# A two-layer recurrent decoder step: the eight gate chunks of each layer as three products of split operands

## The chip, the cores and the metric

The kernel runs on one core of a Trainium2 chip. The metric is the device time of one execution in microseconds (us). Three executions of the kernel before took 351.13, 352.21 and 356.64 us; the median, 352.21 us, is the time before.

## The reference, cut to what matters

One inference step of two layers. Each layer normalises its input, projects it with `w_in`, runs four groups of heads side by side (S5, HGRN2, GLA, RetNet), multiplies their outputs by SiLU of a gate that the same projection gives, and projects the result back with `w_out`.

```
h = rmsnorm(x, p['norm_w'])
proj = jnp.einsum('bld,dn->bln', h, p['w_in']).astype(f32)
(s5_u, s5_z, hg_q, hg_f, hg_i, hg_z, gla_q, gla_k, gla_v, gla_lr, gla_z,
 ret_q, ret_k, ret_v, ret_z) = jnp.split(proj, offs, axis=-1)
...
mix = jnp.concatenate([y_s5 * silu(s5_z), y_hg * silu(hg_z),
                       y_gla * silu(gla_z), y_ret * silu(ret_z)], axis=-1)
out = jnp.einsum('bln,nd->bld', mix, p['w_out'].astype(f32))
return x + out.astype(x.dtype), (s5_re, s5_im, hg_new, gla_new, ret_new)
```

There are 256 prompt positions and 8 samples, so 264 columns in every product; the model width is 1024, and everything is float32.

## The kernel before, in words

Activations lie with the width on the 128 partitions: `x`, `h` and `zs` are 8 tiles (KT) of 128x264. The input projection is cut into 25 chunks (NCH) of 128 output rows. Chunks 0 to 16 are the inputs of the four head groups (16 of them full products, one a narrow low-rank one), chunks 17 (NP) to 24 are the eight gates. A full chunk is eight float32 matmuls of 128x128 weights by 128x264 activations that add up in one PSUM bank (`product`, L477, matmul at L490); the profile shows two records for each. Three banks are used in turn, and a bank is free again when ScalarE has copied it out: `evac` for chunks 0 to 16, `silu` (L946) for the gates, which writes `zs`.

Weights come by DMA from SyncE's queue into a ring of 12 slots of 256 KB, two slots a chunk (`chunk`, L397). A slot is loaded again when TensorE has finished the half chunk that read it (`half_used`), so the loads run six chunks ahead. Other loads and stores lie between them on the same queue, in the order written out in the block of SyncE, and each waits for its own condition there.

Between the chunks TensorE does the work of the heads, in an order written out by hand: among the gates `ret_scores` after chunk 17, `s5_turn` and `s5_response` after 18, `s5_inputs` (L557) after 19; chunks 20, 21 and 22 follow without a break; then `s5_outputs` and `gated_outputs` twice (L570 to L679), chunk 23, `ret_outputs`, `sample_outputs`, the gate of the S5 group (`glu_gate`, L725), `ret_means` and chunk 24. After chunk 24 come the head norms and the output projection.

VectorE works in an order written out by hand too. From chunk 14 on it is: `rotary`, `diagonal`, `carry` (the block states), `s5_chunk_angles`, `ret_decay` (waits for `ret_scores`), `s5_within` (waits for `s5_response`), `s5_scan` (waits for `s5_inputs`; its end releases `s5_outputs`), `sample_states`, `s5_gelu` (waits for the second `s5_outputs`), and the gathering of the outputs. ScalarE copies chunks out, and among the gates it also does `s5_relay` (24 small copies), two sines and `s5_turned` (four copies that `s5_inputs` waits for).

The output projection `project_out` treats its last six tiles otherwise: each weight tile W and the activation A are split into a high part (rounded to the format float32r) and the rest, and the product is taken as three float32r products, high by high, high by low and low by high (L764). ScalarE writes the high part (`high_part`, L851, and `high_operand`, L857), VectorE the low part by a subtraction (`low_part`, L1475, and `low_operand`, L1470). Three of these tiles get their parts by DMA from GpSimd's queue instead (`split_weights`, L1637, adds the weights onto the negated high part). Then `residual` (L1480) adds the product to `x`.

## Time and profile before

| | |
|---|---|
| executions | 351.13, 352.21, 356.64 us |
| profiled execution | 353.67 us |
| its span, first to last instruction | 351.8 us |
| TensorE's mean granted clock | 0.99 of full speed |
| busy: TensorE, weight loads, VectorE, ScalarE, GpSimd | 94%, 80%, 67%, 34%, 12% of the span |
| layer 0's chunks 17 to 24 | 93.27 to about 151.3 us of the span |
| layer 1's chunks 17 to 24 | 258.26 to about 314.6 us of the span |

Times in views of the trace count from the start of the span. The profiled execution lies 1.46 us above the median of the three, and 1.87 us of it lie outside the span. Matmul records overlap, since matmuls are pipelined; the chain of work gives the time from one step to the next, and that is what a matmul costs. Two executions differ by up to 5.5 us here, so a change of under 2% (7 us) isn't told from none.

### The profile page before, as it was taken

What the parts mean: (1) busy time and instruction counts of PE and PEld (TensorE: products, weight loads), DVE (VectorE), ACT (ScalarE), POOL (GpSimd) and SP (SyncE); (2) the same over time, 40 slices, a digit from 0 to 9 for tenths busy, and PEclk for the clock granted to TensorE, in tenths of its full rate; (3) what the DMA queues carried; (4) which work ended last, traced back from release to release, by engine and by line L of the source; (5) the groups of instructions that cost most, each with busy time, mean ns of one, the idle gap of its engine ahead of it and who ended that gap; (6) DMA issues with size and microseconds to landing.
All of it is one profiled execution on the core that took longest, in us unless ns stands there. A gap on an engine that the chain in (4) does not pass through costs nothing.

```text
span 351.8 us, 6392 instructions
## 1 busy us (share of the span) xinstructions
PE 330.3 (94%) x2546; PEld 280.9 (80%) x2546; DVE 236.1 (67%) x501; ACT 121.0 (34%) x262; POOL 43.4 (12%) x81
## 2 busy tenths in 40 slices
PE   7899998889999999989979999999999999989991
PEld 6688876667889898869967888887888989877990
DVE  2574499986628978485749727596644897686454
ACT  4243001150691003583412620115177010566321
POOL 4018530006000000250000000000600000120000
PEclk9999999999999999899999999999999999999997
DMA  8977622232531500799915472322262242476503
GB/s 281 380 258 229 241 95 86 61 109 72 163 111 61 180 2 2 240 199 273 351 39 159 141 268 91 119 80 102 92 182 64 102 136 66 124 192 120 184 1 123
DMA packets 28013, 50.85 MB, mean 145 GB/s; under 512 B 6288, under 2 KB 6864, under 8 KB 27984
## 3 DMA queue, kind: packets, MB, share of 16 engines
q1 hardware_dynamic: 25968, 44.06, 37.9%
q0 software_dynamic: 1728, 6.29, 7.5%
q8 instruction: 20, 0.33, 0.4%
q10 hardware_dynamic: 288, 0.09, 0.1%
q14 instruction: 9, 0.07, 0.1%
HBM read 46.80 MB, written 3.64 MB: 143 GB/s over the span
## 4 chain that ended last, share of the span: by engine, by line
PE 75%; DVE 13%; POOL 4%; ACT 4%; issue 2%; DMA 1%; DVEq 0%; POOLq 0%; ACTq 0%
PE pr L490 41%; PE pr L764 10%; DVE att L1327 2%; PE wk L557 2%; DVE h L1059 2%; PE wk L679 2%; PE wk L504 2%; PE wk L725 2%; POOL lev L1577 2%; PE wk L602 1%; POOL lev L1579 1%; PE wk L570 1%; DMA x<-in_xt 1%; PE wk L671 1%; PE wk L617 1%
## 5 line engine op out<-in xcount | busy, mean ns | idle before, releaser
L490 PE MATMUL pr<-h,wring 128*128 128x264 f32 x768 | 178.9, 389 | 3.2 <-DVE h L1059 3.2
L490 PEld LDWEIGHTS pr<-h,wring 128*128 128x128 f32 x768 | 143.3, 190 | 30.0 <-issue 5.9
L764 PE MATMUL pr<-a_hi,w_hi 128*128 128x264 f32 x96 | 27.6, 288 | 0.0
L764 PE MATMUL pr<-a_lo,w_hi 128*128 128x264 f32 x96 | 27.2, 283 | 0.0
L764 PE MATMUL pr<-a_hi,w_lo 128*128 128x264 f32 x96 | 27.2, 283 | 0.0
L877 ACT ACTIVATE v<-pr 128x264 f32<-128x264 f32 x12 | 4.7, 388 | 48.2 <-PE pr L490 48.2
L865 ACT ACTIVATE h<-x 128x264 f32<-128x264 f32 x24 | 9.5, 420 | 32.8 <-DVE x L1480 30.7
L948 ACT ACTIVATE zs<-pr 128x264 f32<-128x264 f32 x16 | 6.0, 384 | 41.7 <-PE pr L490 41.7
L1327 DVE COPY_PREDICATED att<-masks,wk 128x512 f32<-128x512 int32 x20 | 17.6, 950 | 1.0
L764 PEld LDWEIGHTS pr<-a_lo,w_hi 128*128 128x128 f32 x96 | 18.1, 188 | 0.1
L764 PEld LDWEIGHTS pr<-a_hi,w_hi 128*128 128x128 f32 x96 | 18.1, 188 | 0.1
L764 PEld LDWEIGHTS pr<-a_hi,w_lo 128*128 128x128 f32 x96 | 18.0, 188 | 0.0
L1633 POOL DMA_DIRECT2D w_hi<-in_w_out x6 | 3.6, 611 | 105.9 <-PE wk L691 105.9
L602 PEld LDWEIGHTS wk<-qe,k 64*128 64x128 f32 x160 | 10.5, 187 | 7.6 <-DVE qe L1316 5.2
L1480 DVE TENSOR_TENSOR x<-x,pr 128x264 f32<-128x264 f32 x16 | 6.9, 429 | 14.5 <-PE pr L764 12.6
L1611 POOL COPY f<-eb 128x24 f32<-128x24 f32 x2 | 0.4, 204 | 127.2 <-DVE kd L1366 92.5
L602 PE MATMUL wk<-qe,k 64*128 64x64 f32 x160 | 12.2, 270 | 3.9 <-DVE qe L1316 3.9
L490 PE MATMUL pr<-zs,wring 128*128 128x264 f32 x64 | 15.1, 389 | 0.6 <-DVE zs L1464 0.6
L1059 DVE SCALAR_TENSOR_TENSOR h<-x,parm,u 128x264 f32<-128x264 f32 x24 | 10.0, 488 | 7.3 <-ACT u L844 7.3
L1226 DVE COPY tmat<-wk 32x128 f32<-32x128 f32 (+3 forms) x16 | 7.7, 483 | 10.4 <-PE wk L546 9.9
L490 PEld LDWEIGHTS pr<-zs,wring 128*128 128x128 f32 x64 | 12.0, 190 | 3.4 <-DVE zs L1464 1.4
L959 ACT ACTIVATE ub<-u 32x128 f32<-32x128 f32 x32 | 13.7, 429 | 0.8
(281 smaller groups left out, 539.6 us busy)
## 6 DMA issues: line engine op xcount, KB each, us to landing
wring<-in_w_in SPq DMA_DIRECT2D x100, 256.0 KB, 3.0
wring<-in_w_out SPq DMA_DIRECT2D x20, 256.0 KB, 3.7
w_hi<-in_w_out POOLq DMA_DIRECT2D x6, 512.0 KB, 4.3
w_lo<-in_w_out POOLq DMA_DIRECT2D x6, 512.0 KB, 7.8
x<-in_xt SPq DMA_DIRECT2D x2, 528.0 KB, 4.7
out_y<-h SPq DMA_DIRECT2D x4, 264.0 KB, 2.0
s5m_t<-in_s5m SPq DMA_DIRECT2D x2, 512.0 KB, 4.4
ss<-in_hg_in SPq DMA_DIRECT2D x2, 512.0 KB, 4.0
```

Of the source, the lines that this page charges most:

```text
L490: mm = nc.tensor.matmul(ring_bank(layer, i)[:, 0:TT], wring[:, slot, n, :], act_in[:, k, :], start=(k == 0), stop=(k == KT - 1))
L504: mm = nc.tensor.matmul(wk[:, 0, 0:TT], ones_d[:, :], h[:, k, :], start=(k == 0), stop=(k == KT - 1))
L557: mm = nc.tensor.matmul(wk[:, 2 * n + s // 4, a:a + NS + SC], gtr[:, n, s, :], ub[:, s, 0:NS + SC], start=True, stop=True)
L602: nc.tensor.matmul(wk[:, 2 * (n % 2) + r, a:a + 64], k3[rows, t, S], right[rows, t, T, :], start=True, stop=True)
L679: mm = nc.tensor.matmul(wk[rows, kind, TP * t + BL * b:TP * t + BL * b + BL], st, q, start=False, stop=(t == 1 and b == NB - 1), skip_grou ...
L725: mm = nc.tensor.matmul(wk[:, m, 0:TT], wg[:, k, m, :], yg[:, k, :], start=(k == 0), stop=(k == 1))
L764: mm = nc.tensor.matmul(ring_bank(layer, i)[:, 0:TT], w[:, j % WSLOTS, n, :], a[:, k, :], start=(k == 0 and p == 0), stop=(k == KT - 1 and ...
L865: step(fn(h[:, k, :], x[:, k, :], ACT.Square), sq_ready)
L959: step(fn(dst, src[:, :, :, 3 - q], ACT.Copy))
L1059: step(stt(out=h[:, k, :], in0=x[:, k, :], scalar=par(weights + k), in1=rstd, op0=ALU.mult, op1=ALU.mult), signal)
L1226: step(cp(qrt(tmat, q)[:, 4 * half:4 * half + 4, 32 * (3 - q):P], src))
L1327: step(nc.vector.copy_predicated(out[:, :, part], mk, data[:, :, part]), lvl_used if g else None)
```

## The change

Chunks 17 to 24 of both layers are taken as three float32r products of split operands, as the last tiles of the output projection are already.

- The high part of a chunk's weights is written by ScalarE into a new ring `p_hi` of four half chunks (`high_chunk`); the call for chunk i+2 stands right behind the copying out of chunk i. The low part is written by VectorE over the weights themselves in the weight ring (`low_chunk`), at places written into its order.
- The input `h` is split into `h_hi`, which lies in the place of `x`, and `h_lo`, which lies in a new tile `sq`. ScalarE does the high part (`high_input`), VectorE the low part (`low_input`, between `diagonal` and `carry`).
- Since `x` is overwritten, layer 1's `x` is first copied to DRAM (`x_kept`) by two DMAs on SyncE's queue, behind the weights of chunks 2 and 4. In both layers `x` is loaded back by two DMAs after chunk 24, and `residual` waits for them.
- To make room, the weight ring has 10 slots instead of 12, the squares of the norm go to `sq`, the gates go to `h` instead of `zs`, and `qk` goes to the end of `qm`.
- `s5_relay` on ScalarE is cut into two halves: one at its old place, the other behind the gate of chunk 17.

The diff, without most of its unchanged lines and without most of the renaming of `zs` to `h` and of the squares to `sq`:

```
-RING = 12
+RING = 10
+HRING = 4
+FIRST = 17
+AHEAD = HRING // 2
-zs = sb("zs", KT, TT)
+p_hi = sb("p_hi", HRING, KH, P, dt=F32R)
+sq = sb("sq", KT, TT)
-qk = zs[:, 3:6, :]
+qk = flat_qm[:, 1280:2048].rearrange("p (a t) -> p a t", a=3)
+p_lo = over("p_lo", wring, RING, KH, P)
+h_hi = over("h_hi", x, KT, TT)
+h_lo = over("h_lo", sq, KT, TT)
+x_kept = nc.dram_tensor("x_kept", [P, KT, TT], F32, kind="Internal").ap()
...
+def part_at(layer, i, half):
+    return 2 * (layer * (NCH - FIRST) + i - FIRST) + half
+def chunk_slot(layer, i, half):
+    return (layer * 2 * RCH + 2 * i + half) % RING
...
+            if layer and i in (2, 4):
+                n = i // 2 - 1
+                sp.wait_ge(out_used, (layer - 1) * KT + KH * n + KH)
+                part = slice(KH * n, KH * n + KH)
+                sp.dma_start(x_kept[:, part, :], x[:, part, :]).then_inc(x_out, 16)
...
+            if i == 4:
+                sp.wait_ge(proj_done, layer * NCH + NCH)
+                if layer:
+                    sp.wait_ge(x_out, 32 * layer)
+                for n in range(2):
+                    part = slice(KH * n, KH * n + KH)
+                    sp.dma_start(x[:, part, :], (x_kept if layer else xt)[:, part, :]).then_inc(x_back[n], 16)
...
-                mm = nc.tensor.matmul(ring_bank(layer, i)[:, 0:TT], wring[:, slot, n, :], act_in[:, k, :],
+                mm = nc.tensor.matmul(ring_bank(layer, i)[:, 0:TT], wring[:, slot, n, :], h[:, k, :],
+    def product_of_parts(layer, i):
+        ring_free(pe, layer, i)
+        for half in range(2):
+            slot = use[0] % RING
+            use[0] += 1
+            at = part_at(layer, i, half)
+            pe.wait_ge(plo_ready, at + 1)
+            if i == FIRST:
+                pe.wait_ge(hlo_ready, layer * 2 + half + 1)
+            for n in range(KH):
+                k = KH * half + n
+                for p, (w, a) in enumerate(((p_hi[:, at % HRING, n, :], h_hi), (p_hi[:, at % HRING, n, :], h_lo),
+                                            (p_lo[:, slot, n, :], h_hi))):
+                    mm = nc.tensor.matmul(ring_bank(layer, i)[:, 0:TT], w, a[:, k, :],
+                                          start=(k == 0 and p == 0), stop=(k == KT - 1 and p == 2))
+            mm.then_inc(proj_done if half else half_done, 1)
...
     def project(layer, i):
-        product(layer, i, proj_done, 2 * layer if i == 0 else None)
+        if i < FIRST:
+            product(layer, i, proj_done, 2 * layer if i == 0 else None)
+        else:
+            product_of_parts(layer, i)
...
-            step(fn(a_hi[:, part, :], zs[:, part, :], ACT.Copy), ahi_ready)
+            step(fn(a_hi[:, part, :], h[:, part, :], ACT.Copy), ahi_ready)
+    def high_chunk(layer, i):
+        for half in range(2):
+            slot = chunk_slot(layer, i, half)
+            act.wait_ge(w_in_sem[slot], 16 * ((layer * 2 * RCH + 2 * i + half) // RING + 1))
+            at = part_at(layer, i, half)
+            if at >= HRING:
+                before, last = (layer, i - AHEAD) if i - AHEAD >= FIRST else (layer - 1, NCH - AHEAD + i - FIRST)
+                if half == 0:
+                    act.wait_ge(half_done, before * (NCH + KT) + last + 1)
+                else:
+                    act.wait_ge(proj_done, before * NCH + last + 1)
+            step(fn(p_hi[:, at % HRING, :, :], wring[:, slot, :, :], ACT.Copy), phi_ready)
+    def next_high(layer, i):
+        if FIRST <= i + AHEAD < NCH:
+            high_chunk(layer, i + AHEAD)
+    def high_input(layer):
+        for half in range(2):
+            act.wait_ge(h_ready, layer * KT + KH * half + KH)
+            if layer:
+                act.wait_ge(x_out, 32 * layer)
+            part = slice(KH * half, KH * half + KH)
+            step(fn(h_hi[:, part, :], h[:, part, :], ACT.Copy), hhi_ready)
...
                 act.wait_ge(x_in[2 * k // KT], 16)
             if n:
                 act.wait_ge(out_used, (n - 1) * KT + k + 1)
-            step(fn(h[:, k, :], x[:, k, :], ACT.Square), sq_ready)
+            step(fn(sq[:, k, :], x[:, k, :], ACT.Square), sq_ready)
             if n and PLAIN <= k < KT - WSLOTS // 2:
                 for j in (2 * (k - PLAIN) + WSLOTS, 2 * (k - PLAIN) + WSLOTS + 1):
                     high_part(n - 1, j)
...
         act.wait_ge(proj_done, layer * NCH + i + 1)
         m = dst.shape[0]
         step(fn(dst, ring_bank(layer, i)[0:m, 0:TT], ACT.Copy, scale=scale), chunk_evac)
+        next_high(layer, i)
     def sines(s, c):
         step(fn(s[:, :, :], s[:, :, :], ACT.Sin, scale=TWO_PI))
...
     def silu(layer, i):
         act.wait_ge(proj_done, layer * NCH + i + 1)
-        step(fn(zs[:, i - NP, :], ring_bank(layer, i)[:, 0:TT], ACT.Silu), chunk_evac)
-    def s5_relay(layer):
+        step(fn(h[:, i - NP, :], ring_bank(layer, i)[:, 0:TT], ACT.Silu), chunk_evac)
+        next_high(layer, i)
+    def s5_relay(layer, groups):
         settle()
         if layer:
             act.wait_ge(y_done, layer * 2)
-        for a in range(4):
+        for a in groups:
             src = qrt(u, a)[:, :, 0:TP].rearrange("p t (k j) -> p t k j", j=SL)
             for q in range(4):
                 dst = qrt(ub, q)[:, :, NS:NS + SC].rearrange("p (t s) k -> p t s k", t=2)[:, :, a, :]
...
         evac(layer, C_GV0, v[:, 2, :])
         evac(layer, C_GV1, v[:, 3, :])
         turned(layer, 0, vt[:, :, 0:2, :])
+        high_input(layer)
         evac(layer, C_RQ, r2[:, 0, :])
         turned(layer, 1, vt[:, :, 2:4, :])
         evac(layer, C_RK, r2[:, 1, :])
...
         use_silu()
         turned(layer, 4, vt[:, :, 4:6, :])
         evac(layer, C_U1, u[:, 1, :])
-        s5_relay(layer)
+        s5_relay(layer, range(0, 2))
         turned(layer, 5, krt[:, :, :])
         for i in range(NP, NCH):
             if i == NCH - 2:
...
                 step(fn(glu[:, :, :], wk[:, 0:2, 0:TT], ACT.Tanh, scale=0.5), glu_tanh)
                 negated_high(layer)
             silu(layer, i)
+            if i == NP:
+                s5_relay(layer, range(2, 4))
             if i == NP + 1:
                 act.wait_ge(angles_ready, layer + 1)
                 sines(sinc, cosc)
...
         m = m4[:, :, :].rearrange("p s k -> p (s k)")
         step(nc.vector.tensor_tensor_scan(sv[1], m, sv[0], 0.0, ALU.mult, ALU.add))
         step(nc.vector.tensor_tensor_scan(sv[3], m, sv[2], 0.0, ALU.mult, ALU.add))
+        low_chunk(layer, NP + 5)
         settle()
         step(tt(t[0], t[1], co, ALU.mult))
         step(tt(t[2], t[3], sn, ALU.mult))
...
         step(tt(w_lo[:, j % WSLOTS, :, :], wring[:, ring_slot(layer, j), :, :],
                 w_hi[:, j % WSLOTS, :, :].bitcast(F32), ALU.subtract), wlo_ready)
+    def low_chunk(layer, i):
+        for half in range(2):
+            slot, at = chunk_slot(layer, i, half), part_at(layer, i, half)
+            dve.wait_ge(phi_ready, at + 1)
+            step(tt(p_lo[:, slot, :, :], wring[:, slot, :, :], p_hi[:, at % HRING, :, :].bitcast(F32), ALU.subtract), plo_ready)
+    def low_input(layer):
+        for half in range(2):
+            dve.wait_ge(hhi_ready, layer * 2 + half + 1)
+            part = slice(KH * half, KH * half + KH)
+            step(tt(h_lo[:, part, :], h[:, part, :], h_hi[:, part, :].bitcast(F32), ALU.subtract), hlo_ready)
     def residual(layer, m):
+        if m % KH == 0:
+            dve.wait_ge(x_back[m // KH], 16 * (layer + 1))
         dve.wait_ge(out_done, layer * KT + m + 1)
         step(tt(x[:, m, :], x[:, m, :], ring_bank(layer, NCH + 8 + m)[:, 0:TT], ALU.add), out_used)
     def sum_squares(layer, m):
         dve.wait_ge(sq_ready, (layer + 1) * KT + m + 1)
         settle()
-        step(tt(h[:, 0, :], h[:, 0, :], h[:, m, :], ALU.add), sum_ready if m == KT - 2 else None)
+        step(tt(sq[:, 0, :], sq[:, 0, :], sq[:, m, :], ALU.add), sum_ready if m == KT - 2 else None)
     step(nc.vector.memset(ones_d[:, :], 1.0 / D), zero_ready)
     step(nc.vector.memset(sr[:, :, 0:1], 0.0))
...
                 s5_b(layer, n - 3)
         rotary(layer)
         diagonal(layer)
+        low_input(layer)
         carry(layer)
         s5_chunk_angles(layer)
+        low_chunk(layer, NP)
+        low_chunk(layer, NP + 1)
         ret_decay(layer)
+        low_chunk(layer, NP + 2)
         s5_within(layer)
+        low_chunk(layer, NP + 3)
+        low_chunk(layer, NP + 4)
         s5_scan(layer)
+        low_chunk(layer, NP + 6)
         sample_states(layer)
         s5_gelu(layer)
+        low_chunk(layer, NP + 7)
         gather_outputs(layer, 0)
         s5_gelu_end(layer)
         s5_back(layer, (0, 1))
```

## Rows read from the trace of the kernel before

**Rows 1.** The page: busy time and share of the span of each engine.

```profile
PE 330.3 (94%) x2546; PEld 280.9 (80%) x2546; DVE 236.1 (67%) x501; ACT 121.0 (34%) x262; POOL 43.4 (12%) x81
```

**Rows 2.** The chain of work in order of time: start us, us, engine, what.

```profile
93.27 3.56 PE pr L490 x16
...
109.48 3.52 PE wk L557 x32
113.00 10.73 PE pr L490 x48
123.73 0.42 PE wk L570 x2
...
134.70 3.76 PE pr L490 x16
...
151.30 0.39 ACT zs L948
...
162.72 17.44 PE pr L764 x144
...
258.26 3.56 PE pr L490 x16
```

**Rows 3.** VectorE in order of time: start us, us, instruction, [idle before, releaser].

```profile
85.41 0.36 DVE L1352 COPY s<-wk 128x192 f32<-128x192 f32 x1 [2.71 <-PE wk L636]
...
93.29 0.69 DVE L1139 TENSOR_TENSOR cosc<-lev 128x512 f32<-128x512 f32 x1
98.39 1.23 DVE L1371 TENSOR_TENSOR gates<-wk,cs 128x1024 f32<-128x1024 f32 x1 [4.41 <-PE wk L657]
...
105.77 4.08 DVE L1226 COPY tmat<-wk 32x128 f32<-32x128 f32 x8 [4.96 <-PE wk L546]
109.89 2.19 DVE L1229 SCALAR_TENSOR_TENSOR tmat<-cs,parm,tmat 128x128 f32<-128x128 f32 x8
113.04 0.69 DVE L1243 TENSOR_TENSOR lev<-wk,cosc 128x512 f32<-128x512 f32 x1 [0.96 <-PE wk L557]
...
118.29 1.20 DVE L1258 TENSOR_TENSOR_SCAN lev<-lev 128x512 f32<-128x512 f32 x1
...
122.98 0.68 DVE L1269 TENSOR_TENSOR si<-lev 128x504 f32<-128x504 f32 x1
...
142.98 0.16 DVE L1399 COPY v<-wk 64x8 f32<-64x8 f32 x1 [2.33 <-PE wk L714]
...
158.00 2.49 DVE L1470 TENSOR_TENSOR a_lo<-zs,a_hi 128x1056 fp32r<-128x1056 f32 x2
...
167.12 1.29 DVE L1475 TENSOR_TENSOR w_lo<-wring,w_hi 128x512 fp32r<-128x512 f32 x2 [0.48 <-ACT w_hi L851]
```

**Rows 4.** ScalarE in order of time: columns as in rows 3.

```profile
71.62 0.39 ACT L877 ACTIVATE ke<-pr 128x264 f32<-128x264 f32 x1 [2.96 <-PE pr L490]
...
104.01 2.04 ACT L943 ACTIVATE qm<-wk 128x512 f32<-128x512 f32 x4
...
156.84 1.07 ACT L857 ACTIVATE a_hi<-zs 128x1056 fp32r<-128x1056 f32 x1
...
166.47 1.14 ACT L851 ACTIVATE w_hi<-wring 128x512 fp32r<-128x512 f32 x2
```

**Rows 5.** Stretches of 1 us: busy us of PE, PEld, DVE, ACT, POOL; granted clock; DMA share; GB/s.

```profile
144.00:145.00 1.00, 1.00 (x3) 0.80 (x3) 0.96 (x2) 0.00 (x0) 0.00 (x0) 0.50 0.86 299
...
182.00:183.00 1.00, 0.00 (x0) 0.00 (x0) 0.26 (x1) 0.68 (x2) 0.00 (x0) 1.00 0.00 0
...
308.00:309.00 1.00, 0.90 (x4) 0.83 (x5) 0.91 (x8) 0.00 (x0) 0.00 (x0) 1.00 1.05 385
...
348.00:349.00 1.00, 0.00 (x0) 0.00 (x0) 1.00 (x4) 0.00 (x0) 0.00 (x0) 0.63 0.94 355
```

**Rows 6.** DMA issues: transfer, queue, count, KB each, median us from issue to landing.

```profile
w_lo<-in_w_out POOLq DMA_DIRECT2D x3, 512.0 KB, 9.3
...
x<-in_xt SPq DMA_DIRECT2D x2, 528.0 KB, 4.7
```

18 lines of the change are left out of this document (10 added, 8 removed).

## The prediction

> **What bounds the kernel now.** The busy times come first [rows 1]: TensorE 94%, VectorE 67%, ScalarE 34%. That makes TensorE the first suspect, but it is a mean over stages with different limits, so the chain of work is read next, over the gate chunks of layer 0 [rows 2]. From 93.27 to 151.3 us the chain stays on TensorE: each step starts where the one before ends, and nothing else stands between. Chunks 20 to 22 run from 113.00 to 123.73, then `s5_outputs` starts at once. So today every 0.1 us taken from a gate chunk looks like 0.1 us won. The third view, VectorE in order of time, says how much room lies beside that [rows 3]. What the reader is to see there is one date: the last operation that `s5_outputs` waits for (`si`, L1269) runs from 122.98 to 123.66, and `s5_outputs` starts at 123.73. VectorE is ready 0.07 us before TensorE asks. From the end of `s5_response` (105.77) on, VectorE's own chain of `s5_within` and `s5_scan` is as long as TensorE's: 105.77 to 123.66, with 0.96 us of idle time in it. The two engines are tied there, in layer 1 too, where the pattern starts at 258.26 instead of 93.27 [rows 2].
>
> **The change part by part.**
>
> *The product.* A float32 gate chunk costs 10.73 / 3 = 3.58 us, from chunks 20 to 22 [rows 2]. Three passes with operands of the same shapes and formats cost 17.44 / 6 = 2.91 us, from the six split tiles of the output projection [rows 2]. That is 0.67 us less for each of 16 chunks, 10.7 us at most. A chunk that follows another kind of work takes 3.76 us to its successor (chunk 23) [rows 2], 0.19 us more; I let the new one have this surplus too (3.10). A page of the Trainium skill, "FP8 and Floating Point Precision", section "TensorE Precision Notes", counts a true float32 product as four passes through the array. By that three passes should cost 3/4 of 3.58, which is 2.68 us, and the sum below would come out 0.5 us a layer lower; the rows have 2.91, and the sum goes by them.
>
> *The splitting.* VectorE gets 16 half chunks and two half inputs a layer. A pair of half chunks takes 1.29 us, say 1.3 with its waits, the two half inputs 2.49 us [rows 3]: 8 × 1.3 + 2.5 = 12.9 us. ScalarE gets 8 pairs of 1.14 us and two halves of 1.07 us [rows 4]: 11.3 us. These are durations of the same operations on the same shapes. What counts is where each stands in its engine's fixed order:
>
> - `high_input`, 2.1 us on ScalarE, stands ahead of the copy at 71.62, before which ScalarE is idle for 2.96 us [rows 4]. Hidden; without that room it would cost TensorE nothing until a bank is late.
> - `low_input`, 2.5 us, stands ahead of `carry`, before which VectorE is idle for 2.71 us [rows 3]. It just fits: 0 to 0.3 us.
> - Chunk 17. Its low part stands behind `s5_chunk_angles`, which ends at 93.29 + 0.69 = 93.98 [rows 3]. The first half is ready at about 94.7. TensorE would have begun at 93.27 and now begins 1.4 us later, ends 0.8 us later than before (1.4 − 0.67), and has made that up to 0.1 us when chunk 18 ends. `ret_decay`'s idle time of 4.41 us takes the low part of 18, and the 4.96 us ahead of `s5_within` that of 19 [rows 3]. So `s5_response` ends when it did, near 105.8, and the two gains of chunks 17 and 18 have gone into the late start.
> - ScalarE ahead of `s5_inputs`. Four pairs of high parts (17 to 20), 4.6 us, come ahead of `s5_turned`, which ended at 104.01 + 2.04 = 106.05 [rows 4]; it ends by 110.6 at the latest. `s5_inputs` started at 109.48 and could start at 108.9 [rows 2]; so it starts up to 1.1 us late and ends at 113.0 to 114.1. This doesn't decide, because of the next point.
> - The tied stretch. `s5_within` ends at 109.89 + 2.19 = 112.08 [rows 3]. Then come the low parts of 20 and 21, 2.6 us: `s5_scan` starts at 114.7 instead of 113.04. It lasted 123.66 − 113.04 = 10.62 us, and now holds the low part of chunk 22 too, 1.3 us, behind the scans. Its `si` ends at 114.7 + 10.6 + 1.3 = 126.6, and `s5_outputs` starts at 126.7 instead of 123.73: 3.0 us later. The 2.0 us that chunks 20 to 22 save are lost in two waits: chunk 22 can't begin before its first low half, near 121.9 (the scans end at 119.49, plus 1.7 us, plus 0.7), and `s5_outputs` waits again.
> - Behind it. From `s5_outputs` to chunk 23 the work of TensorE is unchanged. Chunk 23 saves 0.66 us and chunk 24 0.67 us, so the layer ends 3.0 − 1.33 = 1.7 us later. The low parts of 23 and 24 stand where the product is 10 us or more away. They push the gathering of the outputs: it has an idle time of 2.33 us at 142.98 [rows 3], one low part (24) of 1.3 us in the way and the late chain ahead of it, so about 0.7 us is left. ScalarE's later work keeps its idle times, since all of its high parts are done by then.
>
> *The transfers.* The loads back of `x` are two of 528 KB; the same transfer took 4.7 us at the start [rows 6]. They are issued at the end of chunk 24 (151.3 before), and the first split tile of the output projection starts 11.4 us after that [rows 2]; the first `residual` falls one plain tile, 3.6 us, earlier. SyncE's queue now waits for the end of chunk 24 before them, and behind that wait lie the state outputs, which nothing waits for soon, and the last three weight tiles, needed from the sixth output tile on, at 162.72 + 3 × 2.91 = 171.4. They run beside GpSimd's three transfers of low parts (9.3 us to landing [rows 6]), which the third output tile waits for. Nothing in the trace shows these together. From below the cost is 0, if all land in those 11.4 us; from above it is one transfer's 4.7 us, by which the low parts could land late. I take 0, since 9.3 and 4.7 us lie within the distance one by one, and keep 0 to 4.7 us a layer for the range. The two copies of `x` to DRAM wait on SyncE's queue for `residual` 3 and 7 of layer 0, with the weights of chunks 3 and 5 queued behind. `residual` 7 comes at the end of the split tiles, 162.72 + 17.44 = 180.2 [rows 2]; chunk 5 comes after the norm and five more chunks of 3.6 us, and chunk 3 as far behind `residual` 3: 0. The ring of 10 slots still loads five chunks ahead, 18 us at 3.6 us each, against a transfer of the same order as those in rows 6: 0.
>
> *The sum.* Per layer: +1.4 (late start of 17) − 1.3 (17, 18) + 2.9 (VectorE in the tied stretch, after what is left of the former) − 1.3 (23, 24) = +1.7 us; two layers, +3.4 us. The profiled execution of before was 353.67 us (351.8 of span), so a like one would be 357.1 us. It stands 1.46 us above the median of the three; by the median the time is 352.21 + 3.4 = 355.6 us. This is 1% slower, less than the 2% that can be told from no change here.
>
> **The rivals.**
>
> *TensorE keeps its gain (faster).* If VectorE's pieces fell into its idle times, the 10.7 us would stay, 352.2 − 10.7 = 341.5 us; with only half of it 347. For it: TensorE's 94%, and VectorE's idle times of 2.71, 4.41 and 4.96 us in that stretch [rows 3]. Against: three low parts, 3.9 us, stand behind the last of these idle times and ahead of the date on which `s5_outputs` hangs, where 0.96 us is free. It decides from the point where less than 3 us of those pieces lie on that path, and the order in the code puts them all there.
>
> *The clock falls in the new waits (slower).* TensorE would now stand idle for about 2.4 us ahead of chunk 22 and 1.9 us ahead of `s5_outputs`, with little between. The granted clock is 0.50, the 1.2 GHz level, at 144 us, although TensorE was never idle there, and 1.00, the 2.4 GHz level, in the same step of layer 1 at 308 [rows 5]. It is at the upper level in the idle stretch at 182, and falls to a mean of 0.63 late in the idle stretch at the end (348) [rows 5]. So an idle stretch alone has not brought it down, and a busy one has not always held it. If it falls, the work behind the wait takes twice as long for some us; a step like chunk 22 or `s5_outputs` (2.9 us each) would lose as much as it lasts. Two such steps in each layer give 4 × 2.9 = 11.6 us, 367 us; one in each layer 361.4 us. From one in each layer on, the change is slower by over 2%. A rule of the Trainium skill stands behind this rival: "TensorE: Matmul & The Clock Gate", section "Loop structure matters more than you think", holds that matmuls stay at the full clock while they come back to back, and that waits between bursts take it away. The idle stretch at 182 does not bear it out, the one at 348 does.
>
> *The transfers are late.* At the upper bound above, 4.7 us in one layer or 2.4 in each: 355.6 + 4.7 = 360.3 us. For it: the DMA share was 1.05 already in a stretch just ahead, at 308 [rows 5]. Against: 11.4 us of distance.
>
> *The three passes are no faster here.* If they took 3.58 us, chunks 23 and 24 would save nothing and the time would be 355.6 + 2 × 1.3 = 358.2 us. The split tiles of the output projection speak against it.
>
> **How the numbers follow.** My forecast has a chance of 0.66 (about 352.5 to 358.5, from ±0.8 us in each layer for the sums of waits and the ±1.5 us between profile and median); TensorE keeps its gain 0.08; the clock 0.15; the transfers 0.09; no faster passes 0.02. Below 345.2 us (faster by 2%) lies nearly all of the first rival that keeps more than half: 0.07. Above 359.3 us lie most of the clock's share, half of the transfers' and a little of the forecast's tail: 0.19. The rest is 0.74. The range from 351 to 361.5 us takes in the forecast, the transfers and one fall of the clock in each layer.
>
> **What the profile would show.** Right: the chain leaves TensorE ahead of chunk 22 and of `s5_outputs` and passes over VectorE (`low_chunk`, `s5_scan`); gate chunks take 2.9 us; `s5_outputs` starts 3 us late and the silu of chunk 24 1.7 us late, in both layers; `residual` waits for TensorE only. Wrong: a chain that stays on TensorE from chunk 17 to 24 (first rival); a granted clock under 1 around chunk 22 (second); `residual` or the third output tile waiting for a DMA (third). The prediction fails most easily at the 1.3 us of a low part or if ScalarE, not VectorE, turns out to be late.

## The result and the profile after

| | median | lowest to highest | executions |
|---|---|---|---|
| before | 352.49 us | 351.13 to 356.64 | 6 |
| after | 356.93 us | 354.56 to 357.13 | 6 |

The ratio is 1.0118, with an interval of 1.0076 to 1.0159: slower, by less than 2%. The forecast was 355.6 us. The profiled execution of after is its fastest, 354.56 us with a span of 352.8 us; that of before took 353.67. Executions of one kernel differ here by the clock that TensorE was granted, so the mean granted clock stands beside the times below; ratios leave out executions over 1.5% above the fastest of their kernel, and where too few remain none is given.

The engines' line of the page, which answers to [rows 1]:

```profile
PE 322.2 (91%) x2674; PEld 281.3 (80%) x2674; DVE 258.9 (73%) x537; ACT 141.7 (40%) x298; POOL 47.4 (13%) x81
```

TensorE lost 8 us of work, VectorE got 23 and ScalarE 21, and the time grew. The chain of work in layer 0 (start us, us, engine, what) answers to [rows 2]:

```profile
86.91 3.58 PE pr L519 x16
...
92.11 3.14 PE pr L537 x24
...
103.54 0.28 DVE tmat L1308
...
112.29 0.69 DVE lev L1325
...
119.46 4.68 PE pr L537 x24
...
124.15 0.44 PE wk L620 x2
...
140.02 1.32 POOL w_hi L1739 x2
141.34 6.41 DMA w_hi<-in_w_out
...
147.77 1.06 ACT w_lo L1057
148.83 0.28 ACT h L1026
```

Before, this stretch was TensorE from end to end. Now the chain leaves it three times: for the 1.6 us ahead of chunk 17 (92.11), from 103.54 to 119.33 us, where VectorE runs `s5_within` (L1308), four half low parts (L1566), the first part of `s5_scan` and the first low half of chunk 22, and behind chunk 23. Chunk 22 takes 4.68 us and ends at 124.14, in the same moment as `si` (below, 124.09). Behind chunk 23 the chain passes over GpSimd's loads of `w_hi` (L1739) and ScalarE's negated copies of them (L1057), which stand ahead of the silu of chunk 24 (148.83, L1026). That is a tie too: the last product of chunk 24 ends at 148.68. Before, ScalarE had been idle for 1.18 us there, and in layer 1 it still is for 0.34 us. VectorE in order of time, beside [rows 3]:

```profile
80.05 2.49 DVE L1572 TENSOR_TENSOR h_lo<-h,h_hi 128x1056 fp32r<-128x1056 f32 x2
...
91.32 2.49 DVE L1566 TENSOR_TENSOR p_lo<-wring,p_hi 128x512 fp32r<-128x512 f32 x4
96.80 1.23 DVE L1454 TENSOR_TENSOR gates<-wk,cs 128x1024 f32<-128x1024 f32 x1 [2.99 <-PE wk L707]
...
98.54 1.28 DVE L1566 TENSOR_TENSOR p_lo<-wring,p_hi 128x512 fp32r<-128x512 f32 x2
...
103.54 4.08 DVE L1308 COPY tmat<-wk 32x128 f32<-32x128 f32 x8 [3.12 <-PE wk L596]
...
109.76 2.49 DVE L1566 TENSOR_TENSOR p_lo<-wring,p_hi 128x512 fp32r<-128x512 f32 x4
...
118.65 1.26 DVE L1566 TENSOR_TENSOR p_lo<-wring,p_hi 128x512 fp32r<-128x512 f32 x2
...
123.41 0.68 DVE L1352 TENSOR_TENSOR si<-lev 128x504 f32<-128x504 f32 x1
```

Of the idle times that VectorE had before, 2.99 us (ahead of 96.80) and 3.12 us (ahead of 103.54) are still there; the rest went to the low input (80.05) and the low parts at 91.32 and 98.54. From 103.54 us on it has none, and in that stretch lie 2.49 and 1.26 us of low parts. A group of the page and one of its DMA issues (it answers to [rows 6]), and the two loads back of `x` in layer 0 by themselves, since the page puts them together with the first loads of `x` (median of the four 7.5 us):

```profile
L1566 DVE TENSOR_TENSOR p_lo<-wring,p_hi 128x512 fp32r<-128x512 f32 x32 | 20.2, 684 | 0.1
...
x<-x_kept SPq DMA_DIRECT2D x2, 528.0 KB, 10.3
```

```profile
L474 SPq DMA_DIRECT2D x<-in_xt x2: 328/636/943, 148.7 to 149.1; - x2
...
DMA to landing us min/median/max: 10.1/11.8/13.5
```

So the first load back of layer 0 was issued at 148.7 and landed at 158.8 us. The first `residual` runs at 158.82, right behind VectorE's own copies: the load delayed nothing, but by a few hundredths of a microsecond.

The granted clock in 1-us stretches, columns as in [rows 5]:

```profile
117.00:118.00 1.00, 0.00 (x0) 0.00 (x0) 1.00 (x2) 1.00 (x3) 0.00 (x0) 1.00 0.75 223
122.00:123.00 1.00, 1.00 (x7) 1.00 (x7) 0.97 (x3) 0.00 (x0) 0.00 (x0) 0.50 0.82 229
```

TensorE is idle at 117 us, at the lower clock in chunk 22 (122), at the upper one again from 124 us on, when `s5_outputs` runs.

To compare the two traces I count from the start of chunk 16, the last one that is unchanged: 89.49 us in before's chain of work (chunk 17 follows at 93.27 [rows 2]) and 86.91 in after's; in layer 1 254.48 and 251.89. The lines for this, from before's chain (chunk 16, `glu_gate`; in layer 1 chunk 16, `s5_outputs`, the silu of chunk 24) and from after's chain of layer 1 (chunk 16, `s5_outputs`, `glu_gate`):

```profile
89.49 3.56 PE pr L490 x16
...
143.10 3.53 PE wk L725 x8
...
254.48 3.56 PE pr L490 x16
...
288.73 0.42 PE wk L570 x2
...
314.60 0.39 ACT zs L948
```

```profile
251.89 3.58 PE pr L519 x16
...
289.25 0.44 PE wk L620 x2
...
307.99 3.70 PE wk L775 x8
```

| from chunk 16's start, us | before, layer 0 | after, layer 0 | before, layer 1 | after, layer 1 |
|---|---|---|---|---|
| `s5_inputs` starts | 19.99 | 19.99 | | |
| `s5_scan` starts | 23.55 | 25.38 | | |
| `s5_outputs` starts | 34.24 | 37.24 | 34.25 | 37.36 |
| silu of chunk 24 starts | 61.81 | 61.92 | 60.12 | 63.63 |
| the same without the gate step's lower clock | 60.30 | 61.92 | 60.12 | 61.95 |

The last line takes out what `glu_gate` took over its 2.02 us when the clock happened to be down in it: 3.53 us in before's layer 0, 3.70 us in after's layer 1 (there the silu starts at 315.52). The layers ended 1.62 and 1.83 us later, 3.45 us together, where the forecast had 3.4. From chunk 24 to the next layer's chunk 16 the two traces agree within 0.15 us. One more stretch does not: the first chunk of all starts at 13.31 us in before's profile and at 10.73 in after's, for the same instructions (see the last section). That, and `glu_gate`, is why the profiled executions differ by 0.9 us only.

### The profile page after: what moved, and what is told of

Same layout as the page of the kernel before. It is cut to its first block, busy times and chain, and to the rows that moved or that the text cites. A ratio compares the mean times of both kernels' runs of the same rounds, so it can differ in the third digit from the quotient of the medians.

```text
span 352.8 us, 6766 instructions
## 1 busy us (share of the span) xinstructions
PE 322.2 (91%) x2674; PEld 281.3 (80%) x2674; DVE 258.9 (73%) x537; ACT 141.7 (40%) x298; POOL 47.4 (13%) x81
## 4 chain that ended last, share of the span: by engine, by line
PE 62%; DVE 23%; POOL 4%; ACT 4%; DMA 3%; issue 3%; DVEq 0%; POOLq 0%; ACTq 0%
PE pr L519 24%; PE pr L814 10%; PE pr L537 7%; DVE tmat L1308 2%; DVE att L1410 2%; DVE h L1141 2%; DVE p_lo L1566 2%; DMA w_hi<-in_w_out 2%; PE wk L729 2%; POOL lev L1683 2%; PE wk L652 1%; POOL lev L1685 1%; PE wk L620 1%; DVE tmat L1311 1%; PE wk L721 1%
## 5 line engine op out<-in xcount | busy, mean ns | idle before, releaser
L519 PE MATMUL pr<-h,wring 128*128 128x264 f32 x576 | 134.4, 389 | 3.8 <-DVE h L1141 3.2
L519 PEld LDWEIGHTS pr<-h,wring 128*128 128x128 f32 x576 | 107.5, 190 | 25.0 <-issue 5.5
L537 PE MATMUL pr<-h_hi,p_hi 128*128 128x264 f32 x128 | 39.3, 307 | 8.7 <-DVE p_lo L1566 5.7
L537 PE MATMUL pr<-h_lo,p_hi 128*128 128x264 f32 x128 | 37.7, 294 | 0.0
L537 PE MATMUL pr<-h_hi,p_lo 128*128 128x264 f32 x128 | 37.5, 293 | 0.0
L537 PEld LDWEIGHTS pr<-h_hi,p_hi 128*128 128x128 f32 x128 | 25.5, 199 | 10.4 <-issue 10.0
L537 PEld LDWEIGHTS pr<-h_lo,p_hi 128*128 128x128 f32 x128 | 25.6, 200 | 0.1
L537 PEld LDWEIGHTS pr<-h_hi,p_lo 128*128 128x128 f32 x128 | 25.4, 199 | 0.0
L1566 DVE TENSOR_TENSOR p_lo<-wring,p_hi 128x512 fp32r<-128x512 f32 x32 | 20.2, 684 | 0.1
L1026 ACT ACTIVATE h<-pr 128x264 f32<-128x264 f32 x16 | 6.1, 383 | 31.8 <-PE pr L537 31.8
L921 ACT ACTIVATE p_hi<-wring 128x512 fp32r<-128x512 f32 x32 | 18.3, 623 | 0.1
L1739 POOL DMA_DIRECT2D w_hi<-in_w_out x6 | 3.6, 610 | 106.7 <-PE wk L741 106.7
L1578 DVE TENSOR_TENSOR x<-x,pr 128x264 f32<-128x264 f32 x16 | 6.9, 429 | 14.5 <-PE pr L814 12.4
```

Source lines behind the costliest of these rows:

```text
L519: mm = nc.tensor.matmul(ring_bank(layer, i)[:, 0:TT], wring[:, slot, n, :], h[:, k, :], start=(k == 0), stop=(k == KT - 1))
L537: mm = nc.tensor.matmul(ring_bank(layer, i)[:, 0:TT], w, a[:, k, :], start=(k == 0 and p == 0), stop=(k == KT - 1 and p == 2))
L921: step(fn(p_hi[:, at % HRING, :, :], wring[:, slot, :, :], ACT.Copy), phi_ready)
L1566: step(tt(p_lo[:, slot, :, :], wring[:, slot, :, :], p_hi[:, at % HRING, :, :].bitcast(F32), ALU.subtract), plo_ready)
L1578: step(tt(x[:, m, :], x[:, m, :], ring_bank(layer, NCH + 8 + m)[:, 0:TT], ALU.add), out_used)
```

## Experiments

The theory after the result: the three passes are as fast as forecast, and their gain is spent waiting for VectorE, whose low parts of chunks 20 to 22 lie in the stretch where it was tied with TensorE. Rivals: ScalarE's high parts, the transfers of `x`, the granted clock, TensorE's passes themselves. The edits below are shortened; `...` stands for what is left out.

| kernel | times, us | ratio (interval) | mean granted clock | `s5_outputs`, layer 0 |
|---|---|---|---|---|
| no low parts | 350.89, 356.21, 363.85, 371.05 | none, scatters | 0.97 to 0.935 | 34.44 |
| low parts 20 to 22 on GpSimd | 370.67, 370.99, 379.43, 380.28 | none, scatters | 0.946 to 0.918 | 37.91 |
| before, with VectorE work added | 379.02 to 385.08 | 1.0737 (1.061 to 1.0864) | 0.926 to 0.919 | 37.28 |
| the same, TensorE's wait filled | 359.18 to 360.22 | 1.023 (1.0193 to 1.0267) | 0.985 | 37.27 |
| no copies of `x` | 354.83 to 358.99 | 1.0124 (1.0089 to 1.0159) | 0.971 to 0.981 | 38.17 |
| after, wait ahead of 22 filled | 354.69, 355.65, 362.39, 366.95 | 1.0102 (1.0051 to 1.0153) | 0.99 to 0.956 | 37.23 |
| high passes first | 357.57, 369.05, 374.35, 378.41 | none, scatters | 0.977 to 0.915 | 36.26 |
| low part 17 earlier | 367.05 to 378.76 | 1.0482 (1.0418 to 1.0547) | 0.941 to 0.905 | 38.90 |
| chunk 23 ahead | 360.13 to 363.09 | 1.0285 (1.023 to 1.0339) | 0.973 to 0.966 | 39.98 |
| low parts 20, 21 earlier | 350.80, 363.18, 365.19, 365.58 | none, scatters | 0.99 to 0.953 | 35.88 |
| all three orders | 360.88 to 363.23 | 1.0305 (1.0266 to 1.0345) | 0.966 to 0.952 | 40.20 |
| low parts 20, 21 earlier, waits filled | 349.99 to 355.29 | 1.0001 (0.9955 to 1.0047) | 0.996 to 0.985 | 35.88 |

The last column is counted from the start of chunk 16, in us.

**1. No low parts.**

```
-    low_chunk(layer, NP + ...)                       # all eight on VectorE
-    pe.wait_ge(plo_ready, at + 1)
+    pe.wait_ge(phi_ready, at + 1)
-    (p_lo[:, slot, n, :], h_hi)
+    (p_hi[:, at % HRING, n, :], h_hi)
```

> VectorE's sixteen half-chunk low parts of a layer are left out; the third pass of a gate chunk multiplies with the high part again, so the outputs lack the weights' low parts and TensorE's passes keep their number. The product then waits on the high parts alone. Theory (VectorE's fixed order holds back chunk 17 and s5_outputs): s5_outputs starts about 34.2 us after chunk 16's start, as in the kernel before, or earlier, instead of 37.2; the late start of chunk 17 is gone too. Some 3 us less in each layer than the changed kernel, about 350.5 us, ratio to the kernel before 0.995. Rival (the time is lost on ScalarE's high parts or in TensorE's passes): no gain over the changed kernel, ratio 1.012, and s5_outputs still at 37.2 us.

`s5_outputs` came at 34.44 us, as before the change, though TensorE still made three passes and ScalarE all its high parts. So the 3 us are VectorE's low parts. Of the times only the fastest, 350.89 us, is the expected 350.5; the others show something that I had not expected here. The profiled execution, 371.05 us, in 1-us stretches:

```profile
122.00:123.00 1.00, 0.01 (x1) 0.00 (x0) 1.00 (x2) 0.96 (x3) 0.00 (x0) 1.00 0.47 141
134.00:135.00 1.00, 1.00 (x7) 1.00 (x6) 0.00 (x0) 0.00 (x0) 0.00 (x0) 0.50 0.00 0
```

TensorE waited from 122.0 to 124.0 us for `si`, and from 127 to 147 us it ran at the lower clock though it was busy all the time.

**2. Low parts on GpSimd.** `low_chunk` of chunks 20 to 22 is issued by `pool` with a semaphore of its own; nothing else is changed.

```
-    low_chunk(layer, NP + 3) ... (NP + 5)            # VectorE
+    for i in (3, 4, 5): low_chunk(layer, NP + i)     # GpSimd, ahead of split_weights
```

> The low parts of chunks 20 to 22 are worked out by GpSimd, those of the other five by VectorE as in the changed kernel. Theory: s5_scan starts as soon as s5_within and s5_inputs are done, s5_outputs comes 2.6 to 3 us earlier after chunk 16 than in the changed kernel (about 34.4 us instead of 37.2), and the layer ends 2.8 us earlier if TensorE has nothing else to wait for, ratio to the kernel before 0.997 (351.4 us). Rival (GpSimd and VectorE slow each other, or GpSimd is late with 22): less than half of that, ratio 1.005 or more, with VectorE's own pieces longer than in the changed kernel.

The rival holds: `s5_outputs` came 0.67 us later than in the changed kernel. GpSimd's rows for chunks 20 to 22, and VectorE's in order of time:

```profile
103.49 2.54 POOL L1740 TENSOR_TENSOR p_lo<-wring,p_hi 128x512 fp32r<-128x512 f32 x2 [16.61 <-ACT p_hi L925]
107.80 2.55 POOL L1740 TENSOR_TENSOR p_lo<-wring,p_hi 128x512 fp32r<-128x512 f32 x2 [1.76 <-ACT p_hi L925]
114.80 2.99 POOL L1740 TENSOR_TENSOR p_lo<-wring,p_hi 128x512 fp32r<-128x512 f32 x2 [4.46 <-ACT p_hi L925]
```

```profile
103.66 4.08 DVE L1312 COPY tmat<-wk 32x128 f32<-32x128 f32 x8 [3.11 <-PE wk L600]
107.78 4.29 DVE L1315 SCALAR_TENSOR_TENSOR tmat<-cs,parm,tmat 128x128 f32<-128x128 f32 x8
...
114.88 1.76 DVE L1339 TENSOR_TENSOR lev<-lev 128x512 f32<-128x512 f32 x1
...
120.75 0.69 DVE L1346 TENSOR_TENSOR lev<-lev,cosc 128x512 f32<-128x512 f32 x1
```

While GpSimd subtracts, VectorE's operation on two tiles in SBUF takes 1.76 us instead of 0.69 (the next one 1.78), and the eight steps on `tmat` 4.29 instead of 2.19. The copies out of `wk` at 103.66, which read nothing from SBUF, keep their 4.08 us beside it, and at 120.75, where GpSimd is done, an operation takes the usual 0.69 us. The Trainium skill, "SBUF — State Buffer", section "SBUF: two separate sides", says that VectorE with two operands in SBUF and GpSimd hold one pair of ports in turn, for a whole instruction. These rows agree: 3.75 us taken off VectorE came back as 4.3 us. That the whole took 371 us is mostly the clock: TensorE waits 5.37 us ahead of `s5_outputs`, and behind that wait it runs for 10 us at the lower level in layer 0 and for 24 us in layer 1.

**3. VectorE work added to the kernel before, and then TensorE's wait filled.** Six subtractions of 128x512 into a tile that nobody reads:

```
     s5_within(layer)
+    spare_work(0, 4)
     s5_scan(layer)            # with spare_work(4, 2) behind the two scans
```

> The kernel before, with six subtractions of 128 x 512 into a scratch tile added to VectorE alone: four where the low parts of chunks 20 and 21 stand in the changed kernel, two where that of 22 stands. Nothing reads them. Theory (the two engines are tied there): 3.9 us less the 0.96 us of idle time, so s5_outputs starts 2.9 to 3 us later in each layer and the whole is 5 to 6 us slower, ratio 1.015 to 1.017. TensorE, which has all its float32 products, then waits about 3 us ahead of s5_outputs. Rival (VectorE has room there and TensorE's product is what counts): no change, ratio 1.000.

`s5_outputs` started at 37.28 us, 3.04 later than in before: the date was right, and so is the tie, without any of the change's other parts. But the whole was 7% slower, not 1.7%. Later this was run again with TensorE's empty wait filled:

```
+    filler(layer, 6)          # six 128x264 products into the bank that s5_outputs overwrites
     s5_outputs(layer, 0)
```

> The kernel before with VectorE's six added subtractions, as in the earlier run, and six float32 matmuls of 128 x 264 on TensorE ahead of s5_outputs, 2.7 us of work into a bank that s5_outputs overwrites, so that TensorE's wait of 3.0 us there is filled. Theory (of the 30 us that the added VectorE work cost, only 3 us a layer are the wait itself, and the rest is TensorE at its lower clock behind an empty wait): the granted clock stays at 1.00 through s5_outputs, which still starts 37.3 us after chunk 16, and the whole is 5 to 7 us slower than the kernel before, ratio 1.014 to 1.020. Rival (the wait is not what lowers the clock): ratio 1.07 as in the run without the filling.

The same date, 37.27 us, and 359.9 instead of 383 us. Stretches of the run without and of the run with the filling:

```profile
125.00:126.00 1.00, 0.00 (x0) 0.00 (x0) 0.96 (x3) 0.00 (x0) 0.00 (x0) 1.00 0.00 0
141.00:142.00 1.00, 1.00 (x6) 1.00 (x5) 0.00 (x0) 0.00 (x0) 0.00 (x0) 0.50 0.00 0
```

```profile
125.00:126.00 1.00, 1.00 (x6) 0.85 (x5) 0.97 (x4) 0.00 (x0) 0.00 (x0) 1.00 0.00 0
141.00:142.00 1.00, 1.00 (x7) 0.59 (x7) 0.88 (x5) 0.02 (x1) 0.00 (x0) 1.00 0.00 0
```

Without it the clock is at 0.50 from 126.4 to about 150 us in layer 0 (and from 307 to 331 in layer 1), and all that TensorE does there takes twice as long: `s5_outputs` and the gated outputs, some 11 us at the upper level, and chunk 23 (5.32 us instead of 3.76). With it the clock stays at 1.00 there. The ratio of 1.023 lies a little above the 1.014 to 1.020 expected. The profiled execution has two short falls of the clock elsewhere, at 67 us and in layer 1's `glu_gate`, which took 3.63 us, where before's has one (3.53 us); more is not known of the surplus. So 23 of the 31 us were the clock behind a wait of 3 us, and this can be undone by giving TensorE something to do.

**4. No copies of `x`.** The DMAs to and from `x_kept`, the loads back and the waits on them are left out; the residual is added to the high part of the split input, which is the norm's result, so that the main output lacks x altogether, not its low part alone.

```
-    sp.dma_start(x_kept[:, part, :], x[:, part, :]) ...
-    sp.dma_start(x[:, part, :], (x_kept if layer else xt)[:, part, :]) ...
-    step(tt(x[:, m, :], x[:, m, :], ring_bank(...), ALU.add), out_used)
+    step(tt(x[:, m, :], h_hi[:, m, :].bitcast(F32), ring_bank(...), ALU.add), out_used)
```

> The changed kernel without the two copies of x to DRAM and the two loads back of each layer, and without the waits on them; the residual is added to the high part of the split input, which still lies in the place of x, so the residual lacks x's low part. Theory (the transfers are hidden): 0 to 0.5 us less than the changed kernel, ratio to the kernel before 1.010 to 1.012. Rival (the transfers crowd the weights of the output projection): 2 to 8 us less, ratio 1.006 or below, with the step from chunk 24's end to the first split tile shorter.

1.0124 beside 1.0118: the transfers cost nothing that can be told, although the loads back take 8.7 to 13.5 us to land. (`s5_outputs` is later in this profile because chunk 22 took 5.62 us at the lower clock.)

**5. TensorE's wait ahead of chunk 22 filled.** The same six products ahead of chunk 22 in the changed kernel.

> The changed kernel with six such matmuls in TensorE's wait ahead of chunk 22. Theory (VectorE sets the date of s5_outputs, and TensorE has that much room): added work of 2.7 us a layer costs nothing, s5_outputs still 37.2 us after chunk 16, and chunk 22 runs at full clock; ratio to the kernel before 1.010 to 1.014. Rival (TensorE has no room there, and the low clock in chunk 22 hides it): 2.7 us a layer more, ratio 1.027; or chunk 22 ends earlier, and the clock falls in a wait of 1.7 us ahead of s5_outputs instead, 1.03 or above.

`s5_outputs` at 37.23 us: 2.8 us more work for TensorE moved nothing, so TensorE has that much room and the low clock of chunk 22 (4.68 us there, 3.17 here) had cost nothing either. The room ends there: in experiment 4's profile, with 5.62 us, the same chunk made `s5_outputs` 0.9 us later. Two of four executions took 362 and 367 us at clocks of 0.966 and 0.956. No trace shows these two; the last part of the expectation, a fall behind the 1.61 us of idle time that now stand directly ahead of `s5_outputs`, would do that.

**6. High passes first.** TensorE asks for the low part only ahead of the last four products of a half chunk.

```
-    pe.wait_ge(plo_ready, at + 1)
+    pe.wait_ge(phi_ready, at + 1)
+    # 8 products with p_hi, then: pe.wait_ge(plo_ready, at + 1), 4 products with p_lo
```

> The changed kernel with the passes in another order: in each half chunk the eight products with the high part come first, and TensorE waits for the low part only ahead of the last four. Nothing changes on the other engines. Theory: chunk 17 starts at the end of chunk 16 and chunk 22 at most 1 us after 21, but s5_inputs still waits for ScalarE and s5_outputs for VectorE, 37.2 us after chunk 16; with the clock up no gain, ratio 1.01. TensorE's waits now lie ahead of s5_inputs (1.5 us) and ahead of s5_outputs (2 us or more) instead of ahead of chunks 17 and 22; if a wait there lowers the clock, the short products behind it pay, 5 to 13 us in each layer, ratio 1.03 to 1.07. Rival (the late starts of 17 and 22 were the cost): 2 to 3 us a layer less, ratio 0.996.

`s5_outputs` is 1.0 us earlier in the profiled execution (36.26 us), since chunk 17 ends 1 us earlier, and `s5_response` and VectorE's chain behind it with it. I had expected no change of this date; an earlier end of chunk 17 does move it. But the clock takes the gain back. This execution, the fastest at 357.57 us, waits 2.58 us directly ahead of `s5_outputs` and has 7 us at the lower clock from 124.5 us on:

```profile
122.00:123.00 1.00, 0.00 (x0) 0.00 (x0) 0.96 (x2) 0.25 (x1) 0.00 (x0) 1.00 0.70 234
125.00:126.00 1.00, 1.00 (x6) 1.00 (x6) 1.00 (x1) 0.00 (x0) 0.00 (x0) 0.50 0.00 0
```

The others took 369 to 378 us; no trace shows them. In the profiled one it is as the theory had it: what is earlier on TensorE has become a wait nearer to the work that decides.

**7. Three orders.** Low part 17 ahead of `s5_chunk_angles`; chunk 23 ahead of `s5_outputs` (ScalarE's work on the first outputs then stands behind the gate of chunk 23); low parts 20 and 21 in VectorE's idle time ahead of `s5_within`'s copies, with rings of six (high) and eight (weights) half chunks, and with ScalarE's `s5_relay` parted so that the high part of 21 comes in between; and all together, where the low parts of 18 and 22 are moved up too.

```
+    low_chunk(layer, NP)                  # low part 17 earlier
     s5_chunk_angles(layer)
-    low_chunk(layer, NP)
...
-    if i == NCH - 3: s5_outputs ...       # chunk 23 ahead
+    if i == NCH - 2: s5_outputs ...
...
     step(nc.vector.memset(m4[:, :, 0:1], 0.0))
+    low_chunk(layer, NP + 3)              # low parts 20, 21 earlier
+    low_chunk(layer, NP + 4)
     dve.wait_ge(kt_done, layer + 1)
```

> The changed kernel with one pair of instructions moved on VectorE: the low part of chunk 17 stands ahead of s5_chunk_angles instead of behind it. Theory (chunk 17's late start is VectorE's order): chunk 17 starts right behind chunk 16, some 1.2 to 1.5 us earlier, and everything up to s5_outputs with it: s5_outputs 36.0 us after the start of chunk 16 instead of 37.2. If the granted clock stays up: 2.4 to 3 us less than the changed kernel in both layers together, ratio to the kernel before 1.004. Rival: TensorE only waits longer ahead of chunk 22 (s5_outputs still at 37.2), ratio 1.012.

> The changed kernel with chunk 23's product ahead of s5_outputs on TensorE, and its low part right behind that of 22 on VectorE, inside s5_scan. Theory: si, and with it s5_outputs, comes 1.3 us later than in the changed kernel (38.5 us after the start of chunk 16), but TensorE fills its wait with chunk 23, whose 3.1 us are gone behind s5_outputs: 1.8 us less in each layer, and no room for the clock to fall ahead of s5_outputs; ratio to the kernel before 1.001 to 1.003. Rival (the end of the layer hangs on something else than TensorE there, as the late gathering of the outputs): no change or slower, 1.012 or above.

> The changed kernel with a ring of six half chunks for the high parts (four before) and of eight for the weights (ten before), so that the low parts of chunks 20 and 21 can stand in VectorE's idle time ahead of s5_within's copies, instead of between s5_within and s5_scan. Theory: s5_scan starts when s5_inputs ends, si comes 1.8 us earlier, s5_outputs 35.4 us after the start of chunk 16 instead of 37.2; 3.5 us less in both layers together if the clock stays up, ratio 1.002. TensorE then waits some 1.3 us ahead of chunk 22 and 1.8 us ahead of s5_outputs; if the clock falls there as in the kernel before with VectorE's added work, each fall costs 5 to 13 us and the ratio is 1.02 or above. Rival (the ring of eight is too short): TensorE or ScalarE waits for weights, gain gone.

> The three orders together: the low parts of chunks 17 and 18 ahead of s5_chunk_angles, those of 20 and 21 ahead of s5_within's copies (rings of six and eight), that of 22 ahead of s5_scan, and chunk 23 ahead of s5_outputs with its low part behind the scans. Theory (the gain of TensorE went into waits for VectorE's order alone): no wait of TensorE over 1 us from chunk 16 to 24, so most of the 10.7 us comes back: 4.3 us in each layer by the tied stretch and 1.2 us by chunk 17, 11 us less than the changed kernel, about 342 to 344 us, ratio to the kernel before 0.972 to 0.980. Rival (another engine or the transfers bound the layer): 0.99 or above.

Low part 17 earlier is slower: the chain of work shows what is late next.

```profile
105.58 1.57 ACT qm L1021 x3
...
107.29 6.97 PE wk L607 x32
```

`s5_inputs` starts 20.04 us after chunk 16, as before (19.99): it waits for ScalarE's `s5_turned` (L1021), which comes behind four pairs of high parts. So TensorE waits about 2 us here instead of ahead of 17, the clock falls, and `s5_inputs` takes 6.97 us instead of 3.5 (`s5_outputs` came at 38.90 us instead of the 36.0 expected). Chunk 23 ahead is slower too; there the end of the layer hangs on something else than TensorE, as the rival had it. The chain of work:

```profile
137.84 0.42 ACT lev L1061
...
140.25 1.29 DVE p_lo L1566 x2
...
146.69 0.22 ACT u L1051
...
147.00 3.71 PE wk L775 x8
```

From the second `s5_outputs` it runs over `s5_gelu`, the low part of 24 (L1566) and ScalarE's copies back of the S5 outputs (`s5_back`, L1050 and L1051); `glu_gate` waits 2.21 us for the last of these and starts at 147.00, 57.4 us after chunk 16 (in the changed kernel 55.97). So the rival holds, but for the S5 outputs and not for VectorE's gathering, which the expectation named. 1.8 us of that are the clock, which fell in chunks 22 and 23 (7.59 us instead of 5.8). All three orders together meet waits and falls of the clock at both places, 1.0305. My 0.972 to 0.980 was wrong: layer 0 took 67.46 us from chunk 16 to the silu of chunk 24. The falls of the clock are 4.8 us in `s5_inputs` and chunk 20 (14.42 us from the start of `s5_inputs` to the end of chunk 21, 9.61 in experiment 1), 1.84 in `glu_gate` and 1.10 in the two steps behind it; without them the stretch would by this estimate have taken 59.7, where the changed kernel took 61.9 and before 60.3. So 2.2 of the 5.5 us a layer that I had expected would be left, and the falls of the clock take more than these. ScalarE ahead of `s5_inputs` is one reason for the rest (2.12 us of wait). The other stands ahead of `glu_gate`, where TensorE waits 3.25 us for VectorE, and VectorE had waited for the loads of `sample_values`:

```profile
130.68 2.29 DVE L1463 TENSOR_TENSOR qm<-qm,k 128x2048 f32<-128x2048 f32 x1 [4.59 <-DMA qm<-sample_values]
```

These stand on SyncE's queue behind weights that wait for a slot of the ring, which has eight here. What a longer ring would give was not run.

Low parts 20 and 21 earlier did what was expected of the date, 35.88 instead of 37.24 us (35.4 expected). One execution (350.80 us, clock 0.99) shows the gain, three took 363 to 366 us. With two products in the wait ahead of 22 and three in that ahead of `s5_outputs`:

> The changed kernel with the low parts of chunks 20 and 21 ahead of s5_within's copies (rings of six and eight), as in the earlier run, and with two matmuls in TensorE's wait ahead of chunk 22 and three in that ahead of s5_outputs. Theory: the order gives back 1.8 to 3 us a layer wherever the clock stays up; the filling holds it up in every execution, so all runs lie near the one undisturbed run without filling (350.8 us), ratio to the kernel before 0.994 to 1.000. Rival (the clock falls for other reasons, as ahead of s5_inputs, or the filling delays TensorE): 1.02 or above, or times that scatter over 10 us.

Ten executions between 349.99 and 355.29 us, ratio 1.0001: 4.8 us faster than the changed kernel by the medians, and level with the kernel before. VectorE's rows show where the pieces went:

```profile
103.39 1.89 DVE L1577 TENSOR_TENSOR p_lo<-wring,p_hi 128x512 fp32r<-128x512 f32 x3
...
113.38 0.69 DVE L1336 TENSOR_TENSOR lev<-wk,cosc 128x512 f32<-128x512 f32 x1 [1.08 <-PE wk L614]
```

The four half low parts (the first of them at 102.79 us) now lie in the idle time ahead of `s5_within`'s copies at 106.00 us, and `s5_scan` waits 1.08 us for `s5_inputs` instead of for VectorE. In layer 1 the silu of chunk 24 starts 60.41 us after chunk 16 (before 60.12, after 61.95 by the table above). In layer 0 it is 63.32: the ring of eight delays SyncE's loads of `sample_values` (issued from 119.65 us, 30.3 after chunk 16, instead of 27.3), VectorE waits 3.51 us for them, and the clock falls in `glu_gate`. No version beat the kernel before by more than can be told.

## Why the prediction was right

- The product: 2.91 us a chunk, 3.10 to 3.14 behind other work, as taken from the split tiles. The Trainium skill's four passes ("FP8 and Floating Point Precision", "TensorE Precision Notes") would give 2.68 by the prediction's estimate; the rows decide for 2.91.
- The splitting: pairs of low parts 1.26 to 1.29 us, the half inputs 2.49, pairs of high parts 1.14 to 1.16, all as priced.
- Chunk 17: 1.4 us late, as forecast. By the end of `s5_response` 0.37 us were left of it, not 0.1 (103.51 after 86.91, before 105.72 after 89.49).
- `s5_inputs`: up to 1.1 us late was allowed, it was not late at all; TensorE waited 0.31 us for ScalarE there. The prediction had named this limit and put it aside, as one that does not decide; experiment 7 ran into it.
- The tied stretch: `s5_scan` 1.83 us later (1.7 forecast), `s5_outputs` 3.00 and 3.11 us later (3.0 forecast), by VectorE's low parts alone (experiments 1 and 3).
- Chunks 23 and 24: 3.10 and 2.91 us, 1.3 us won. The layer ends 1.62 and 1.83 us later (1.7 forecast).
- The gathering of the outputs: 1.1 us of its 2.33 us of idle time [rows 3] are left, 0.7 were forecast, so the low part of 24 stayed hidden.
- The transfers: 0, as taken (experiment 4), but with luck. The loads back were priced at 4.7 us and took 10.1 and 13.5 us in layer 0, and the first landed just ahead of the first `residual`, which waits for TensorE and VectorE's own order only. And ScalarE's later work did not keep its idle times: ahead of the silu of chunk 24 the loads of `w_hi` and ScalarE's copies are tied with TensorE in layer 0, which the prediction did not have. The tie cost 0.15 us in the changed kernel; in experiment 1 the silu came 1.0 us after the product.
- The time: 355.6 forecast, 356.93 measured, in the range. The difference of the medians, 4.4 us, is 1 us more than the 3.45 of the traces; the two levels of the first stretch (last section) are larger than that.

One step was wrong, though it did not move the sum: the price of the clock. I gave a step behind a wait "as much as it lasts", 2.9 us. The condition of that rival came true in both layers, the clock was at 0.50 in chunk 22; but the chunk had VectorE's time to hide in. And where the wait stands directly ahead of `s5_outputs`, it is another: from the start of `s5_outputs` to the end of chunk 23 layer 0 took 14.1 us in the changed kernel, 17.3 in experiment 6 and 23.5 in experiment 1, and 25.7 in experiment 3 where before took 14.7: 3, 9 and 11 us for one fall. The change escaped as long as its wait stood ahead of chunk 22, a step with room: the profiled execution shows no such fall, and the times and clocks of the other five (356.83 to 357.13 us, 0.97 to 0.98) leave no room for one of 9 or 11 us (one of 3 they do not exclude); with the wait moved (experiment 6) the profiled one does, and the other three took 11 us or more longer still. The Trainium skill ("TensorE: Matmul & The Clock Gate", "Loop structure matters more than you think") holds that products keep the full clock while they follow each other without waits; the filling in experiment 3 bears that out, the fall in before's `glu_gate`, with TensorE busy around it [rows 5], does not.

What stays open: why the clock stays down for 3 us after one wait and for 24 after another, while TensorE is busy. Executions of one kernel differ by far more than their waits (357.57 to 378.41 us in experiment 6), and so do the layers of one execution: with low parts 20 and 21 earlier, the clock is down for 24 us in layer 0 of the profile and not at all in these steps of layer 1. Open too is the last microsecond of the 4.4.

## What to carry to other kernels

Before work is moved from the busiest engine to a second one, look for the date at which both are awaited together: there each microsecond given to the second engine is paid in full, and what the first one saves turns into a wait. A wait on TensorE can cost several times its length when the work right behind it is on the deciding path; a step with room between the wait and that work, or a few products that nobody needs, holds the price down. And when one limit is moved, price the next ones (here ScalarE ahead of `s5_inputs`, and behind `s5_outputs` the S5 outputs and the loads of `sample_values`) before forecasting the gain.

## What the hardware showed unexpectedly

- Waits of TensorE of 1.5 to 5.4 us were followed by 3, 7, 10, 20 or 24 us at the lower clock, nearly all of them with TensorE busy; a wait of 1.61 us (experiment 5) was followed by none. Six products, 2.83 us in all, kept the clock up where a wait of 3.04 us had brought it down.
- VectorE's operations on two tiles in SBUF took 2.5 times as long while GpSimd subtracted (1.76 us beside 0.69).
- The first chunk started at 10.7 to 11.1 us in six of the profiles and at 12.4 to 13.4 in the other eight, whatever the kernel, with the granted clock shown as 1.00 in both: of the 2.6 us between the two profiles compared here, 2.4 come from the first norm's 16 products, 569 ns each before and 392 after.
